# FFN down weights through a bf16 copy in device memory, and the second half of the output in reverse order

### Which function is being tuned?

```python
D_MODEL = 1024; D_FF = 2816

def conv_ffn(u, w_up, conv_k, w_down):
    h = dwconv3(u @ w_up, conv_k)          # (B, L, 2*D_FF)
    g, up = jnp.split(h, 2, axis=-1)
    return (jax.nn.silu(g) * up) @ w_down

# in each layer
u = modulate_norm(h, norm_ffn_pre[i], s2, sc2)
f = conv_ffn(u, ffn_w_up[i], ffn_conv[i], ffn_w_down[i])
h = gated_residual(h, f, norm_ffn_post[i], g2)      # h + g2 * rms_norm(f) * gain
```

### What was edited?

The program gets a tensor in device memory, `wds`, for bf16 copies of the down weights of both layers. Sixteen DMAs on GpSimd's queue cast them there, memory to memory: those of layer 0 during the FFN input stage of S0, those of layer 1 during the attention of S1. The output stages read the copies over SyncE's queue. The second half of an output stage takes its blocks from 7 down to 0, and blocks 7 and 6 use the tiles that the first half loaded. Besides, the last two of the 22 products of an FFN input stage go to VectorE, the modulation's additions are made once for four weight blocks and not for each, and the scheduler's cost of a float32 matmul is that of 2 passes and no longer 4.

```diff
+KEEP = 2
+SCR = True
...
+    wds = nc.dram_tensor("wds", [2, 8, 128, NCF * 128], BF16, kind="Internal").ap() if SCR else None
...
         def load_w(src, ncols):
             t = Tile(W, (ncols + 1023) // 1024)
-            P.dma("pool", lambda: w_t[:, t.slot * 1024:t.slot * 1024 + ncols], src, ncols * 512, writes=[t])
+            if isinstance(src, tuple):
+                P.dma("sp", lambda: w_t[:, t.slot * 1024:t.slot * 1024 + ncols], src[0], ncols * 256, reads=[src[1]], writes=[t])
+            else:
+                P.dma("pool", lambda: w_t[:, t.slot * 1024:t.slot * 1024 + ncols], src, ncols * 512, writes=[t])
             return t
...
             for part in parts:
+                pt_ = Tile(PB, 1)
                 for bi in range(4):
...
-                    pt_ = Tile(PB, 1)
...
-                                ins = e.matmul(psv(pt_, 2 * j, 2), w3[:, kc, j * 128:(j + 1) * 128],
+                                ins = e.matmul(psv(pt_, 4 * bi + 2 * j, 2), w3[:, kc, j * 128:(j + 1) * 128],
...
-                    c0 = part * 8 + bi * 2
-                    modb = par[:, P_MODB + l * 48 + c0:P_MODB + l * 48 + c0 + 2]
-                    for v in range(2):
-                        P.op("dve", lambda e, v=v, c0=c0, pt_=pt_, modb=modb: e.tensor_tensor(
-                            out=mv[:, c0:c0 + 2, v], in0=psv(pt_, 0, 4).rearrange("p (c v) -> p c v", v=2)[:, :, v],
-                            in1=modb, op=ALU.add), reads=[pt_, "par"], writes=[("modT", l, part, bi, v)], cost=0.16)
-                    yield
+                    if bi < 3:
+                        yield
+                c0 = part * 8
+                modb = par[:, P_MODB + l * 48 + c0:P_MODB + l * 48 + c0 + 8]
+                for v in range(2):
+                    P.op("dve", lambda e, v=v, c0=c0, pt_=pt_, modb=modb: e.tensor_tensor(
+                        out=mv[:, c0:c0 + 8, v], in0=psv(pt_, 0, 16).rearrange("p (c v) -> p c v", v=2)[:, :, v],
+                        in1=modb, op=ALU.add), reads=[pt_, "par"], writes=[("modT", l, part, v)], cost=0.16)
+                yield
...
             for ci, ct in enumerate(U.cts):
                 ss = Tile(PB, 1)
-                ys = []
-                for m in range(KC):
-                    if nk == KC:
-                        if ci == 0:
-                            kept[m] = load_w(wsrc(m), nk * 128)
+                ys = {}
+                back = ci == 1 and nk > KC
+                for mi, m in enumerate(reversed(range(KC)) if back else range(KC)):
+                    if ci == 1 and m in kept:
                         wt = kept[m]
                     else:
                         wt = load_w(wsrc(m), nk * 128)
+                        if nk == KC or m >= KC - KEEP:
+                            kept[m] = wt
...
-                P.op(MUL, lambda e, c=c, g=evs[0], p_=evs[1]: e.tensor_tensor(out=a3[:, c, :], in0=evv(g, 0, 1024), in1=evv(p_, 0, 1024), op=ALU.mult),
+                P.op(MUL if c < NCF - 2 else "dve", lambda e, c=c, g=evs[0], p_=evs[1]: e.tensor_tensor(out=a3[:, c, :], in0=evv(g, 0, 1024), in1=evv(p_, 0, 1024), op=ALU.mult),
...
-            return proj_post_gen(U, l, 3, NCF, lambda m: wdn[l, m], rhs_a, AK, last=(l == 1),
+            return proj_post_gen(U, l, 3, NCF, (lambda m: (wds[l, m], ("wds", l, m))) if SCR else (lambda m: wdn[l, m]), rhs_a, AK, last=(l == 1),
...
-            run(weave(ffn_in_gen(U, 0), mod_gen(0 if U is S0 else 1, side), 0.75))
+            g_ = weave(ffn_in_gen(U, 0), mod_gen(0 if U is S0 else 1, side), 0.75)
+            if SCR and U is S0:
+                for i, _ in enumerate(g_):
+                    if i in (3, 5, 7, 9, 11, 13, 15, 17):
+                        m = (i - 3) // 2
+                        P.dma("pool", wds[0, m], wdn[0, m], NCF * 128 * 768, reads=[("ra", 2 * i)], writes=[("wds", 0, m)])
+            else:
+                run(g_)
...
-        run(attend_gen(S1))
+        for i, _ in enumerate(attend_gen(S1)):
+            if SCR and i % 11 == 10 and i < 88:
+                m = i // 11
+                P.dma("pool", wds[1, m], wdn[1, m], NCF * 128 * 768, reads=AK(m // 2, m % 2), writes=[("wds", 1, m)])
```

More of the change, by code:

```diff
@@ L465, in load_w, with recast @@
             t = Tile(W, (ncols + 1023) // 1024)
-            P.dma("pool", lambda: w_t[:, t.slot * 1024:t.slot * 1024 + ncols], src, ncols * 512, writes=[t])
-            return t
+            if isinstance(src, tuple):
+                P.dma("sp", lambda: w_t[:, t.slot * 1024:t.slot * 1024 + ncols], src[0], ncols * 256, reads=[src[1]], writes=[t])
+            else:
+                P.dma("pool", lambda: w_t[:, t.slot * 1024:t.slot * 1024 + ncols], src, ncols * 512, writes=[t])
+            return t
+        def recast(l, after):
+            for m in range(8):
+                P.dma("pool", wds[l, m], wdn[l, m], NCF * 128 * 768, reads=after(m), writes=[("wds", l, m)])
         P.dma("sp", par, params, P_N * 512, writes=["par"])
@@ L502, in mod_gen, with f @@
                         wf = lambda wt=wt: wv3(wt, 256)
-                    pt_ = Tile(PB, 1)
-                    def f(e, wf=wf, pt_=pt_):
+                    def f(e, wf=wf, pt_=pt_, bi=bi):
                         w3 = wf()
@@ L512, in mod_gen @@
                     P.op("pe", f, reads=wk + ["silu"], writes=[pt_], cost=c_mm(16, 2))
-                    c0 = part * 8 + bi * 2
-                    modb = par[:, P_MODB + l * 48 + c0:P_MODB + l * 48 + c0 + 2]
-                    for v in range(2):
-                        P.op("dve", lambda e, v=v, c0=c0, pt_=pt_, modb=modb: e.tensor_tensor(
-                            out=mv[:, c0:c0 + 2, v], in0=psv(pt_, 0, 4).rearrange("p (c v) -> p c v", v=2)[:, :, v],
-                            in1=modb, op=ALU.add), reads=[pt_, "par"], writes=[("modT", l, part, bi, v)], cost=0.16)
-                    yield
-                mk = [("modT", l, part, bi, v) for bi in range(4) for v in range(2)]
+                    if bi < 3:
[7 more added lines that the diff above has]
+                yield
+                mk = [("modT", l, part, v) for v in range(2)]
                 spec = {1: (0, 0, True), 2: (1, 1, False), 4: (2, 2, True), 5: (3, 3, False)}.get(part)
@@ L536, in modk @@
         def modk(l, part, v):
-            return [("modT", l, part, bi, v) for bi in range(4)]
+            return [("modT", l, part, v)]
         class Unit:
@@ L583, in ones_sum @@
                 P.op(by, lambda e: e.tensor_tensor(out=fbv(rs), in0=psv(ss), in1=sqv(s), op=ALU.add), reads=[s, ss], writes=[rs], cost=cost)
-                P.op("pe", lambda e: e.matmul(psv(ss), ones32_t[:], fbv(rs), start=True, stop=True), reads=[rs, "ones32"], writes=[ss], cost=c_mm(1, 512, 4))
+                P.op("pe", lambda e: e.matmul(psv(ss), ones32_t[:], fbv(rs), start=True, stop=True), reads=[rs, "ones32"], writes=[ss], cost=c_mm(1, 512, 2))
         def norm_gen(U, l, ai, bpart, alt=False, first=False, split=False, by="pe"):
@@ L627, in proj_post_gen, with rstd_and_add @@
             kept = {}
-            def rstd_and_add(ct, ss, ys, rs):
+            def rstd_and_add(ct, ss, ys, rs, ms):
                 hc0 = U.h0 + ct * 512
@@ L632, in rstd_and_add @@
                 rstd(ss, rs, fbv, 512, D)
-                for m in range(KC):
+                for m in ms:
                     yv, yk = ys[m]
@@ L700, in proj_post_gen @@
                         yk = G(c0 + hf * 512, c0 + hf * 512 + 512) + G(c0 + 1024 + hf * 512, c0 + 1024 + hf * 512 + 512)
-                    ys.append((yv, yk))
+                    ys[m] = (yv, yk)
                     P.op("act", lambda e, yv=yv, b=b: e.activation(out=yv(), in_=two(psv(b)), func=AF.Copy),
@@ L706, in proj_post_gen @@
                          reads=[b], writes=[s], cost=c_act(512))
-                    if m == KC - 1:
+                    if mi == KC - 1:
                         rs = Tile(FB, 1)
-                    ones_sum(s, m, ss, rs if m == KC - 1 else None, STAT if nk > KC and not (last and U is PU) else "pe")
+                    ones_sum(s, mi, ss, rs if mi == KC - 1 else None, STAT if nk > KC and not (last and U is PU) else "pe")
                     yield
-                rstd_and_add(ct, ss, ys, rs)
+                rstd_and_add(ct, ss, ys, rs, list(ys))
                 if fix and ct == 0:
@@ L940, in qk_gen @@
                 zk = []
-                P.op("pe", lambda e: e.matmul(psv(b), rrot_t[:], evv(Y), start=True, stop=True), reads=[Y, "rrot"], writes=[b], cost=c_mm(1, 512, 4))
+                P.op("pe", lambda e: e.matmul(psv(b), rrot_t[:], evv(Y), start=True, stop=True), reads=[Y, "rrot"], writes=[b], cost=c_mm(1, 512, 2))
             P.op(COS, lambda e: e.tensor_tensor(out=evv(X), in0=evv(Y), in1=tab[:, 0, ct * 512:(ct + 1) * 512], op=ALU.mult),
@@ L1064, in attend_gen @@
                     P.op("pe", lambda e, db=db, a=acc["P"], st=st: e.matmul(psv(db), ones32_t[:], evv(a), start=st, stop=True),
```

(2 more changed lines are left out.)

### What does the profiler show before the change?

How to read it: one execution, slowest core, us unless ns; L and a number is a source line. 1 busy time by engine, 2 the same in 40 slices (tenths; PEclk the granted TensorE clock), 3 DMA queues, 4 the chain that set the end, 5 groups by cost and what they waited for, 6 DMA issues and landing times.

```text
span 2641.7 us, 35955 instructions; the slowest of 8 cores (2621.4 to 2641.7 us)
## 1 busy us (share of the span) xinstructions
PE 2468.5 (93%) x12007; PEld 1109.4 (42%) x12244; DVE 1728.7 (65%) x2084; ACT 1370.6 (52%) x1974; POOL 839.5 (32%) x783
## 2 busy tenths in 40 slices
PE   2999999998999999998999899998999899999997
PEld 1444444443444444444344334443444344444443
DVE  2658576774677476537899789974877467727733
ACT  3343435542345344436798679879744245424432
POOL 1010002341244034313677167720144124303420
PEclk9999999999999999999999999999999999999998
DMA  8756454547765866683020202033344754486457
GB/s 173 151 92 144 80 93 81 88 70 125 127 116 91 142 113 120 107 145 69 17 33 5 29 1 33 1 59 54 55 74 75 138 113 74 83 164 142 77 101 152
DMA packets 72165, 238.06 MB, mean 90 GB/s; under 512 B 7984, under 2 KB 9520, under 8 KB 71984
## 3 DMA queue, kind: packets, MB, share of 16 engines
q0 software_dynamic: 55280, 205.02, 46.0%
q1 hardware_dynamic: 16704, 30.72, 3.6%
HBM read 426.03 MB, written 14.68 MB: 167 GB/s over the span
## 4 chain that ended last, share of the span: by engine, by line
PE 75%; DVE 8%; DMA 7%; issue 6%; ACT 3%; POOL 0%; SPq 0%; DVEq 0%; ACTq 0%; POOLq 0%
PE ps L744 35%; PE ps L674 19%; PE ps L1007 5%; PE ps L1017 5%; DVE ev L836 4%; DMA wsl<-wdn 4%; PE ps L911 4%; PE ps L574 2%; DMA h<-x_in 2%; PE ps L1032 1%; PE ps L1064 1%; PE ps L941 1%; PE ps L957 1%; ACT ev L826 1%; DVE h L642 1%
## 5 line engine op out<-in xcount | busy, mean ns | idle before, releaser
L744 PE MATMUL ps<-u,wsl 128*128 128x512 bf16 x4508 | 1013.3, 380 | 29.5 <-DVE ev L836 21.2
L836 DVE SCALAR_TENSOR_TENSOR ev<-ps,par,ev 128x1023 f32<-128x1023 f32 (+1 forms) x528 | 665.3, 1278 | 211.8 <-ACT zb L830 120.0
L744 PEld LDWEIGHTS ps<-u,wsl 128*128 128x128 bf16 x4608 | 445.1, 98 | 571.9 <-issue 53.8
L674 PE MATMUL ps<-ra,wsl 128*128 128x512 bf16 x2814 | 657.9, 381 | 25.6 <-DMA wsl<-wdn 18.3
L841 POOL TENSOR_TENSOR ra<-ev 128x1024 bf16<-128x1024 f32 x132 | 315.3, 2389 | 415.9 <-DVE ev L836 294.3
L826 ACT ACTIVATE ev<-ps,par 128x1024 f32<-128x1024 f32 x264 | 293.7, 1113 | 296.0 <-PE ps L744 288.9
L674 PEld LDWEIGHTS ps<-ra,wsl 128*128 128x128 bf16 x2880 | 279.5, 98 | 366.6 <-issue 43.9
L1012 ACT ACTIVATE ev<-ps 128x1024 bf16<-128x1024 f32 x336 | 326.4, 1022 | 40.4 <-PE ps L1007 34.1
L1042 POOL TENSOR_TENSOR ev<-ev 128x512 f32<-128x512 f32 x192 | 223.8, 1166 | 56.1 <-ACT ev L1012 30.9
L839 ACT ACTIVATE ev<-ev 128x1024 f32<-128x1024 f32 x132 | 139.5, 1057 | 193.2 <-DVE ev L836 192.1
L636 DVE SCALAR_TENSOR_TENSOR ev<-ev,coef,fb 128x512 f32<-128x512 f32 x106 | 77.1, 764 | 242.4 <-ACT fb L562 242.2
(11 more groups left out here) (102 smaller groups left out, 2106.4 us busy)
## 6 DMA issues: line engine op xcount, KB each, us to landing
wsl<-wup POOLq DMA_DIRECT2D x132, 512.0 KB, 5.9
wsl<-wdn POOLq DMA_DIRECT2D x96, 704.0 KB, 8.0
wsl<-win POOLq DMA_DIRECT2D x24, 768.0 KB, 8.8
wsl<-modw POOLq DMA_DIRECT2D x29, 512.0 KB, 6.4
h<-x_in SPq DMA_DIRECT2D x48, 256.0 KB, 10.0
h_out<-h SPq DMA_DIRECT2D x48, 256.0 KB, 10.7
ra<-modw POOLq DMA_DIRECT2D x19, 512.0 KB, 12.6
wsl<-wqk POOLq DMA_DIRECT2D x30, 256.0 KB, 5.8
```

Source lines behind the costliest of these rows:

```text
L674: ins = e.matmul(psv(b), w3[:, k, :], rhs_fn(k, ct), start=(k == 0), stop=(k == nk - 1))
L744: ins = e.matmul(psv(T, ct * 512, 512), w3[:, kc, lo:lo + 128], ud[:, kc, ct * 512:(ct + 1) * 512], start=(kc == 0), stop=(kc == KC - 1))
L836: return e.scalar_tensor_tensor(out=dst, in0=src, scalar=fck(j, s, c), in1=dst, op0=ALU.mult, op1=ALU.add)
```

### What were the times without the change?

| | |
|---|---|
| time, median of 3 runs | 2645.8 us |
| the profiled execution | 2642.8 us, span 2641.7 us (slowest core) |
| TensorE (PE) busy | 2468.5 us, 93% |
| VectorE (DVE) busy | 1728.7 us, 65% |
| ScalarE (ACT) busy | 1370.6 us, 52% |
| GpSimd (POOL) busy | 839.5 us, 32% |
| DMA on GpSimd's queue | 205.02 MB, 46.0% of the 16 engines' span |
| DMA on SyncE's queue | 30.72 MB, 3.6% |
| down weight loads | 96, of 704 KB each in bf16, 8.0 us from issue to landing |

### Did it help?

Run time went down by 0.65%.

The changed kernel takes 2628.95 us (median of 6 runs), the kernel before 2645.85 us (6 runs). The ratio is 0.9935, 95% interval 0.9919 to 0.9951: faster by 0.65%. The profiled execution took 2629.8 us; its slowest core spans 2628.7 us, that of before 2641.7 us. Two of the six executions of the changed kernel and one of the six before fell in a slower state of the chip, so all ratios, and all times from here on, leave such executions out: these two kernels then take 2627.5 and 2645.8 us.

What follows compares the result with a forecast made beforehand. The prediction held the kernel bound by TensorE, busy for 2468.5 of 2641.7 us. Its terms summed as 2646 - 15 - 3 - 3 + 2 = 2627 us; it forecast 2626 us, range 2603 to 2648.

Steps and rivals of the forecast that it cites:

- main mechanism: FFN output stages: 12 of 96 down weight loads go, the rest halve in bytes and leave GpSimd's queue; 15 us saved.
- 15 of the 18.3 us of waits on down weights: FFN output stages: fewer, smaller loads off GpSimd's queue save 15 of TensorE's 18.3 us of waits on down weights.
- Fewer stalls may raise the clock, for 3 us: S0's output stages, both layers: granted clock of 0.96 may rise with fewer stalls, saving 3 us more.
- The reverse order with two tiles kept gives a larger lead: Second half of an output stage: starts on two weights already there, so its lead is larger; no separate time given.
- Products on VectorE and fewer small additions: 3 us: Last two products on VectorE shorten the entry to output stages, fewer small additions remove a few waits: 3 us saved.
- The casts are hidden, 2 us lost: First FFN input stage and attention: 16 casts, about 0.55 us of GpSimd issue each, expected hidden; 2 us lost.
- The feared way to a slower kernel: SyncE's in-order queue: loads behind output stores, or an up-projection load behind a cast, stall TensorE some 30 us, for 2660.

### Why was the prediction right, and where two errors cancelled?

The forecast was 2626 us, from 2603 to 2648; the kernel takes 2629 us, against 2646 before. The main mechanism was right. One term had the wrong sign, another is too large when all cores are counted, and gains that the prediction did not name made up for them; that the total is so near is luck.

**The main cause.** The down weights land sooner. A load of the bf16 copy lands 4.4 us after its issue where the casting load of float32 took 8.0 us. TensorE waits for the first blocks of an FFN output stage, where the ring of three tiles has only just come free and there is no lead yet: 8.7 of the 12.6 us of such waits in these stages fell into their first 20 us. With the copies alone in the kernel before, and TensorE's order of work unchanged, waits on down weights fell from 13.0 to 0.4 us as a mean of the cores, TensorE's idle time in the output stages from 35.7 to 23.6 us, and the time from 2647.9 to 2624.9 us. With the copies and an order of work made for them the kernel took 2618.5 us, beside 2645.0 us before on that chip, which is more than the whole change gives (2627.5 beside 2645.8 us).

**"15 of the 18.3 us of waits on down weights".** Right for the slowest core of the profile (18.3 to 4.9 us); as a mean of the cores it is 10 us (13.0 to 3.3), 5 us less than the term.

**"Fewer stalls may raise the clock, for 3 us".** Right in sign, and near in size. The granted clock in S0's output stages, as a mean of the cores, was 0.97 and 0.98 and became 1.00 in both; over 84.2 and 85.8 us that is 84.2 x 0.03 + 85.8 x 0.02 = 4 us, an estimate. With the faster transfers alone, in the old order of work, the clock there was 1.00 too. TensorE's idle time there fell from 5.7 to 1.6 us and from 6.7 to 1.6 us.

**"The reverse order with two tiles kept gives a larger lead".** The prediction gave it no time of its own, and rightly: alone it measured a ratio of 1.0007 (0.9997 to 1.0018). It takes 12 of 96 loads away, but at the boundary of the halves, where waits on weights fell from 3.4 to 2.0 us; the long waits were at the entry to the stage, and one of 4.17 us stood there with the tiles kept too. The little that was saved went into waits for GpSimd's last product, 5.2 us and no longer 0.9 us. Beside the copies, where two products are on VectorE and that wait is gone, the kept tiles brought nothing either: 2620.3 us with them and the modulation as it was, 2618.5 us with the copies alone.

**"Products on VectorE and fewer small additions: 3 us".** This term failed, in size and in sign. Putting the modulation alone back as it was took the changed kernel from 2627.5 to 2620.3 us: the merged additions cost 7 to 9 us. The first large matmul comes at 68.2 us as a mean of the cores, and at 62.9 us with the modulation put back. To add for four weight blocks at once, the modulation holds one of two PSUM tiles while four blocks arrive, and the scheduler makes another order of work around it. With the tile held but the additions not merged, the delay at this point was as large (69.5 us), so it comes with the held tile.

The traces show on what path. In the new order TensorE finishes two blocks of the modulation at about 34 and 38 us, their buffers come free, and GpSimd loads the next two blocks of weights at 35 and 39 us, which before came at 58 us. These loads run while the input tokens arrive. They land 1.05 MB, which at the 188 GB/s of the first 60 us is 5.6 us (an estimate), and the last of the first sixteen token tiles lands 6.8 us later than before (60.6 and 53.8 us), or 6.5 us later than with the modulation put back. The 21.3 us in one piece for which TensorE waits for a PSUM tile are the conspicuous line in the trace, but they end before the last tokens are there and delay nothing. No run moved the two loads alone, so this path is read from traces and not tested by itself. They agree: in the three kernels that issue the two loads early, the sixteenth tile lands at 60.5 to 62.1 us as a mean of the cores, and in the five that don't, at 53.8 to 55.6 us.

I had counted the instructions that go, though the trace of before shows TensorE waiting on such an addition only once, for 1.2 us, and had not asked what comes free earlier. The two products of an input stage moved to VectorE took waits on GpSimd's product from 0.9 us to none; alone they were not run.

**What the prediction did not name.** Waits of TensorE on the last squares of a half fell from 9.3 to 3.5 us in the output stages. They stayed at 9.4 us when only the transfers were faster and the order of work was the old one, and fell to 4.7 us when the order was made for the copies, so most of this is the scheduler's gain: told of shorter loads, it has a block of matmuls ready where it put the waiting sum before. That is 6 us. The other thing is the spread of the cores: over the executions counted the slowest core was 10.1 us above the mean of the eight before (2645.0 and 2634.9 us) and is 6.1 us above it now (2627.5 and 2621.4 us), which is 4 us of the measured time.

**The sum once more,** as means of the cores: of the forecast 19 us, the waits on down weights gave 5 us too little and the merged additions were off by 10 to 12 us; the squares gave 6 us, the spread 4 us, the clock 1 us more than forecast, and the casts did not take their 2 us. That makes 15 to 17 us, where 17 to 18 us were measured.

**"The casts are hidden, 2 us lost".** No loss is to be seen, within the few us to which stages can be compared. They raise the DMA share of the first cast stage from 0.43 to 0.67; the six input stages together are 2.4 us shorter than before, and the attention with what stands ahead of it is 1.8 us longer.

**The feared way to a slower kernel,** loads held up in SyncE's queue behind stores, did not occur: in layer 1, where the stores are, the three output stages take 253.4 us and took 264.1 us before. With the copies on GpSimd's queue the load lands 4.7 us after its issue, not 4.4 us, and the kernel takes 2629.9 and 2631.5 us. The Trainium skill, "DMA: Bandwidth & Descriptors", section "Specifications", gives about 1 us to the first byte for the software path from GpSimd and about 0.6 us for the hardware path; the 0.3 us between the two landings is near the 0.4 us between these.

**Left open.** Of the 10.3 us at the start, 5 to 6 come with the held tile, by way of the later tokens. Most of the rest goes with the granted clock: on six of eight cores it was at the lower level, 1.2 GHz, for 6.8 us between 65 and 74 us, shortly behind TensorE's long wait (0.91 as a mean from 60 to 100 us), and on six it was 0.97 or 0.98 from 100 to 200 us. With the held tile alone one core showed the first and none the second, with nearly the same wait before it. In the changed kernel with its copies on GpSimd's queue, whose start is the same, four of eight cores showed the first, so which cores are hit varies. What in the order of work makes it more likely was not isolated.

### To carry to other kernels

Read where in a stage the waits on a load stand before removing loads: here 12 loads fewer in the middle brought nothing, and a load that lands in half the time removed the waits at the entry. A weight that is cast at each of many reads is a candidate for one cast into memory ahead of time, where the DMA engines have room; the shorter landing also reaches the plan of whoever orders the work. When instructions are merged, look at what they hold while they wait for their last input, and at what a new order of work frees earlier. Here two weight loads that nobody needed yet came 20 us sooner, beside the input tokens that everything waited for, and that cost more than all the additions. And do not take the longest wait in a trace for the cause: follow back from the first instruction that is late to what it waited for last.

### What was not expected of the hardware?

The cores pair off. In the profiled execution of the kernel before, cores 0 and 1 span 2625.8 and 2640.1 us, 2 and 3 2621.4 and 2633.2, 4 and 5 2641.7 and 2626.7, 6 and 7 2625.3 and 2638.0: in each pair one core is 12 to 15 us slower, though all do the same work. The slower core of each pair waited 14.3 to 18.3 us for down weights, the other 8.3 to 10.9 us. With the reverse order and kept tiles alone the same split stood (14.1 to 17.3 us against 7.1 to 8.4 us), on the other core in each pair. Which core of a pair it is changes from one execution of the same kernel to the next: of ten of the kernel before on one chip, core 0 was the slower of its pair in six and core 1 in four.

In the changed kernel the pairs of the profiled execution differ by 5 to 13 us, and the waits are 2.5 to 4.9 us, so what is left of the split is mostly not these waits. Cores 0 and 1 are 13.1 us apart with waits of 3.9 and 3.1 us; their mean granted clocks are 0.990 and 0.993, which over 2628 us is about 8 us (an estimate).

As the time is that of the slowest core, part of the gain is that this core no longer loses as much more than its neighbour. The Trainium skill, "Trainium Architecture — The Big Picture", section "The hierarchy (trn2)", says that cores 0 and 1, 2 and 3, and so on, share a stack of device memory. The pairs of the traces are these, and that the waits are those of two cores reading from one stack fits; no run here gave a core the stack for itself.
